# Reordered key tiles, half output-projection tiles and a float32 norm on ScalarE in an eight-core encoder layer

### Which function is being tuned?

```python
h = x @ w_in
qa, ka, va, qb, kb, vb = jnp.split(h, np.cumsum(IN_SPLITS)[:-1], axis=-1)
ya = diff_attention(rope(qa), rope(ka), va, lam_vecs, lambda_init, subln_g)   # 4 heads, chunk-causal
yb = chunk_rel_attention(qb, kb, vb, rel_bias)    # 8 heads of 64, own chunk and 8 before, bias by distance
x = layer_norm(alpha * x + concat(ya, yb) @ w_o, ln1_g, ln1_b)
x = layer_norm(alpha * x + memory_cross_attention(x, mem, w_mq, w_mk, w_mv, w_mo), ln2_g, ln2_b)
x = layer_norm(alpha * x + jnp.square(jax.nn.relu(x @ w_up)) @ w_down, ln3_g, ln3_b)

# inside: a chunk is 64 tokens
a = softmax(q1 k1) - lam * softmax(q2 k2)                # diff attention, keys up to the own chunk
s = jnp.where(valid, s + bias, NEG_INF); p = softmax(s)  # chunk attention, band of 9 chunks
y = (x - mu) * rsqrt(var + 1e-5) * g + b                 # layer_norm over the features, float32
```

### Which lines change?

The numbers of the units stay as they are; the order changes, and so does who does the norm.

- **Key tiles.** In diff attention the diagonal (masked) block of a group comes first, then 0 to g-1; in the chunk stage tiles without and with bias take turns: 4G-4, 4G, 4G-3, 4G+1, 4G-2, 4G+2, 4G-1, 4G+3 (in group 0, where all four have a bias, 0, 3, 1, 2).
- **Half tiles.** The eight `wo` tiles of the chunk stage become sixteen `wh` units of 8 matmuls on one bank, each with its own DVE add of 128 by 512; the statistics follow the second half.
- **Norm.** `ln` leaves DVE only a product of 128 by 4 (minus mean times reciprocal deviation). ACT makes the bfloat16 tile straight from the float32 one (`xn`) and, later and as a pass of its own, the float32 one (`xh`); POOL's `af` waits for `xh`.
- **Order.** The first four `af` move from the chunk stage to behind it. In the cross attention `xn` stands where `ln` stood, and `xh` with `af` later. `vo` of the first tile of a group waits for three of the four `z`, issues twelve of its 16 matmuls and then waits for the fourth. Two `up` units instead of one stand before the last `z`.

```diff
-DIFF_UNITS = [("d", g, h, i) for p in range(4) for h in range(4) for g in DIFF_SEQ[2 * p:2 * p + 2] for i in range(g + 1)]
+DIFF_UNITS = [("d", g, h, i) for p in range(4) for h in range(4) for g in DIFF_SEQ[2 * p:2 * p + 2]
+              for i in [g] + list(range(g))]
 def chunk_kts(G):
-    return list(range(max(0, 4 * G - 4), 4 * G + 4))
+    if G == 0:
+        return [0, 3, 1, 2]
+    return [kt for n in range(4) for kt in (4 * G - 4 + n, 4 * G + n)]
...
-        wo = [(("wo", t), 3.5, behind) for t in range(4 * G, 4 * G + 4)]
+        wo = [(("wh", t, half), 1.75, behind) for t in range(4 * G, 4 * G + 4) for half in range(2)]
-            c += wo + [(("ln", 0, 0), 0.0, 0)] + [(("af", 0, t), 0.0, 0) for t in range(4)]
+            c += wo + [(("ln", 0, 0), 0.0, 0)] + [(("xn", 0, t), 1.0, 0) for t in range(4)]
-            c += wo[:2] + [(("tr", 0, 0, half), 1.0, 0) for half in range(2)] + wo[2:]
+            c += wo[:4] + [(("tr", 0, 0, half), 1.0, 0) for half in range(2)] + wo[4:]
...
-    return o + [f[0] for f in fills[1]] + [("ln", 0, 1)] + [("af", 0, t) for t in range(4, 8)]
+    return o + [f[0] for f in fills[1]]
...
-    o += scores(1, wo[12:13], normal(0, 2) + normal(1, 0) + wo[13:15]) + values_around(1, turn(0, 2)) + wo[15:16]
-    o += scores(2, turn(1, 0), normal(0, 3) + normal(1, 1)) + values_around(2, turn(0, 3))
-    o += scores(3, turn(1, 1) + ups[:1], normal(1, 2)) + values_around(3, turn(1, 2)) + normal(1, 3)
-    return o + ups[1:] + turn(1, 3)
+    o += affine(0, 0) + scores(0, wo[8:9], cast(0, 1) + wo[9:10] + affine(0, 1) + wo[10:12])
+    o += values_around(0, turn(0, 1))
+    o += scores(1, wo[12:13], cast(0, 2) + cast(1, 0) + wo[13:14] + affine(0, 2) + wo[14:15])
+    o += values_around(1, turn(0, 2)) + wo[15:16] + affine(1, 0)
+    o += scores(2, turn(1, 0), cast(0, 3) + cast(1, 1)) + values_around(2, turn(0, 3)) + affine(0, 3) + affine(1, 1)
+    o += scores(3, turn(1, 1) + ups[:2], cast(1, 2)) + values_around(3, turn(1, 2)) + cast(1, 3)
+    return o + ups[2:5] + affine(1, 2) + ups[5:] + turn(1, 3) + affine(1, 3)
...
 # PE, vo
-                        emptied(e, *[("z", G, h) for h in range(4)])
+                        emptied(e, *[("z", G, h) for h in range(3)])
...
+                    for cs in (range(6), range(6, 8)):
+                        if t % 4 == 0 and cs[0] == 6:
+                            emptied(e, ("z", G, 3))
...
 # ACT
-                    for i in range(4):
-                        e.wait_ge(s_xh[ln], 4 * G + i + 1)
-                        e.copy(xn[ln][i], X[4 * G + i]).then_inc(s_xn[ln], 1)
+                elif k == "xn":
...
+                    e.activation(xn[ln][t % 4], X[t], AF.Identity, scale=rstd[:, ln, t:t + 1],
+                                 bias=nmr[:, ln, t:t + 1]).then_inc(s_xn[ln], 1)
+                elif k == "xh":
...
+                    e.activation(X[t], X[t], AF.Identity, scale=rstd[:, ln, t:t + 1],
+                                 bias=nmr[:, ln, t:t + 1]).then_inc(s_xh[ln], 1)
...
 # DVE
+                elif k == "wh":
...
+                    empties(e.scalar_tensor_tensor(X[t][:, hs], X[t][:, hs], ALPHA, PS[b], ALU.mult, ALU.add), it)
+                    if half == 1:
+                        emptied(e, ("wh", t, 0), it)
+                        stats(0, t)
...
-                    for t in range(4 * G, 4 * G + 4):
-                        e.tensor_scalar(X[t], X[t], mv[:, ln, t, 0:1], rstd[:, ln, t:t + 1], ALU.subtract,
-                                        ALU.mult).then_inc(s_xh[ln], 1)
+                    e.scalar_tensor_tensor(nmr[:, ln, 4 * G:4 * G + 4], mv[:, ln, 4 * G:4 * G + 4, 0], -1.0,
+                                           rstd[:, ln, 4 * G:4 * G + 4], ALU.mult, ALU.mult).then_inc(s_nmr[ln], 1)
```

More of the change, by code:

```diff
@@ L509, in build_program @@
         s_rstd = [sem(f"ln_rstd{i}") for i in range(2)]
+        s_nmr = [sem(f"ln_shift{i}") for i in range(2)]
         s_xh = [sem(f"ln_unit{i}") for i in range(2)]
@@ L633, in affine @@
             def affine(ln, t):
-                e.wait_ge(s_xn[ln], t + 1)
+                e.wait_ge(s_xh[ln], t + 1)
                 if t == 0:
@@ L848, in _ @@
                     done(chain(PS[b], [(VT[:, 2 * h + r, mt * 128:(mt + 1) * 128], w[:, 2 * h + r, :]) for r in range(2)]), it)
+                elif k == "wh":
+                    t, half = it[1:]
+                    G = t // 4
+                    if t % 4 == 0 and half == 0:
+                        emptied(e, ("dt", 2 * G), ("dt", 2 * G + 1), *[("ct", G, hp) for hp in range(4)])
+                    b = claim(it)
+                    done(chain(PS[b], [(YC(c, t * 128, (t + 1) * 128), wcols(14 + half)[:, c, :]) for c in range(KC)]), it)
                 elif k == "wo":
```

35 lines of the change are left out of this document (24 added, 11 removed).

### What did one profiled run look like?

How to read it: one execution, slowest core, us unless ns; L and a number is a source line. 1 busy time by engine, 2 the same in 40 slices (tenths; PEclk the granted TensorE clock), 3 DMA queues, 4 the chain that set the end, 5 groups by cost and what they waited for, 6 DMA issues and landing times.

```text
span 1265.6 us, 19235 instructions; the slowest of 8 cores (1261.0 to 1265.6 us)
## 1 busy us (share of the span) xinstructions
PE 1068.8 (84%) x6810; PEld 548.3 (43%) x6912; DVE 634.7 (50%) x953; ACT 471.0 (37%) x639; POOL 311.3 (25%) x252
## 2 busy tenths in 40 slices
PE   3999888889876674566898768999999999999994
PEld 1444554555653332233443434444444444444441
DVE  2445235364635644334476775883333333333897
ACT  3442655555654434344514254430022012002442
POOL 3446000000110003200503957850000000000577
PEclk9999999999989676667799789999999999999998
DMA  9905211020776620000300041214044040402122
GB/s 144 190 1 81 55 18 17 2 34 1 94 108 121 160 54 1 1 1 2 100 1 1 1 67 30 38 34 67 1 67 60 8 66 1 67 1 34 67 84 116
DMA packets 40811, 63.13 MB, mean 50 GB/s; under 512 B 2192, under 2 KB 28176, under 8 KB 40720
## 3 DMA queue, kind: packets, MB, share of 16 engines
q0 software_dynamic: 31760, 38.28, 21.0%
q1 hardware_dynamic: 8960, 23.63, 5.4%
HBM read 89.68 MB, written 8.39 MB: 77 GB/s over the span
## 4 chain that ended last, share of the span: by engine, by line
PE 71%; DVE 13%; issue 7%; ACT 6%; POOL 2%; DMA 1%; DVEq 1%; ACTq 0%; POOLq 0%
PE psall L696 61%; PE psall L783 3%; DVE arena L1299 2%; PE psall L755 2%; ACT arena L987 2%; ACT arena L993 2%; DVE psall L1231 2%; PE psall L763 1%; PE psall L702 1%; DVE arena L1292 1%; DMA arena<-x 1%; PE psall L795 1%; PE psall L869 1%; DVE arena L1140 1%; POOL arena L637 1%
## 5 line engine op out<-in xcount | busy, mean ns | idle before, releaser
L696 PE MATMUL psall<-arena 128*128 128x512 bf16 (+1 forms) x3738 | 843.3, 382 | 46.9 <-DVE arena L1318 8.6
L696 PEld LDWEIGHTS psall<-arena 128*128 128x128 bf16 x3840 | 375.8, 100 | 487.4 <-issue 86.6
L1043 ACT ACTIVATE arena<-psall 128x1024 f32<-128x1024 f32 x64 | 65.4, 1024 | 304.2 <-PE psall L696 294.7
L987 ACT ACTIVATE arena<-psall 128x1024 bf16<-128x1024 f32 (+1 forms) x144 | 131.4, 975 | 82.8 <-PE psall L755 82.7
L1324 DVE TENSOR_TENSOR arena<-arena 128x1024 bf16<-128x1024 f32 x64 | 99.8, 1569 | 109.3 <-ACT arena L1043 109.3
L993 ACT ACTIVATE arena<-psall 128x1024 bf16<-128x1024 f32 (+3 forms) x112 | 74.9, 702 | 89.1 <-DVE psall L1231 77.8
L637 POOL TENSOR_TENSOR arena<-arena 128x1024 f32<-128x1024 f32 x32 | 80.1, 2504 | 99.7 <-ACT arena L1016 99.7
L783 PE MATMUL psall<-arena 128*128 128x129 bf16 x1088 | 79.8, 223 | 20.3 <-POOL arena L664 9.6
L1349 DVE TENSOR_TENSOR arena<-arena,psall 128x1024 f32<-128x1024 f32 x47 | 57.3, 1219 | 71.1 <-PE psall L696 71.1
L783 PEld LDWEIGHTS psall<-arena 128*128 128x128 bf16 x1088 | 67.5, 99 | 40.4 <-issue 34.1
L639 POOL TENSOR_TENSOR arena<-arena 128x1024 f32<-128x1024 f32 x32 | 80.0, 2499 | 4.9 <-POOL arena L637 0.4
(11 more groups left out here) (115 smaller groups left out, 743.8 us busy)
## 6 DMA issues: line engine op xcount, KB each, us to landing
arena<-x SPq DMA_DIRECT2D x4, 2048.0 KB, 15.6
arena<-w_up POOLq DMA_DIRECT2D x8, 1024.0 KB, 13.1
arena<-w_down POOLq DMA_DIRECT2D x8, 1024.0 KB, 11.1
out<-arena SPq DMA_DIRECT2D x15, 512.0 KB, 2.6
arena<-w_in POOLq DMA_DIRECT2D x6, 1024.0 KB, 11.8
arena<-x POOLq DMA_DIRECT2D x16, 256.0 KB, 20.3
arena<-lnp SPq DMA_DIRECT2D x3, 1024.0 KB, 11.0
arena<-arena SPq DMA_DIRECT2D x32, 64.0 KB, 6.2
```

The source lines that it names most:

```text
L696: i = e.matmul(out, lhs, rhs, start=n == 0, stop=n == len(pairs) - 1)
L987: empties(e.activation(p[:, :, 0:w], pspair(b)[:, :, 0:w], AF.Exp, scale=0.125), it)
L1043: empties(e.activation(rl[n % 2].rearrange("p (t n) -> p t n", t=2), pspair(b), AF.Relu), it)
```

### How long did it take before?

| | us |
|---|---|
| time, median of 3 runs | 1266.07 (1265.47 to 1266.79) |
| the profiled execution's own time | 1267.16 |
| its span on the slowest core | 1265.6 |
| spans of the eight cores | 1261.0 to 1265.6 |
| PE busy | 1068.8 (84%) |
| DVE, ACT, POOL busy | 634.7, 471.0, 311.3 |

### What happened to the run time?

Run time went down by 3.2%.

The kernel after takes **1225.3 us** (1224.82 to 1226.53) where the one before took 1266.07: a ratio of 0.9679, 95% interval 0.9662 to 0.9696. The forecast was 1210, with a range of 1192 to 1230. The profiled execution took 1225.08 us and has a span of 1223.5, against 1265.6 before: 42.1 us, where the sum of the prediction had 57.

What follows compares the result with a forecast made beforehand. The prediction took PE, with 71% of the chain of waits, to bound the kernel by how it is fed, DVE second. It summed 1267.2 - 18.5 - 9 - 7 - 22.5 = 1210 us, range 1192 to 1230.

Steps and rivals of the forecast that it cites:

- part 1: Chunk stage: moving `af` out ends the 21.65 us mask wait, ACT's norm passes cost 2.5; net -18.5 us.
- part 2: Chunk stage: half tiles save 12 us, the new order of key tiles loses 3; together -9 us.
- part 3: Diff stage: with the diagonal first, most of 9.6 us of mask waits go; -7 us.
- part 4: Cross attention: norm off DVE cuts PE's waits from 25.3 to 6.3 us, clock gives 3.5; together -22.5 us.
- rival A: Chunk stage gives nothing beyond the stall: biased-tile chain and low-clock halves eat the gain; 1228 us, chance 0.15.
- B: Cross attention: new waits behind DVE's small norm product, 3 us at four joints, return 12 us; 1222 us, chance 0.14.
- C: Clock rises with the long waits gone, in chunk stage and cross attention; 1195 us, chance 0.12.
- D: Slower: opening units of the diff stage break PE's work and it gets the low clock; chance 0.02.
- E: Passes on POOL or ACT meet another wait as long as the 21.65 us stall; 1228 us, chance 0.01.

Runs made afterwards that it cites:

- e6: The kernel after with key tiles in rising order and whole `wo` tiles instead of halves: 1216.7 us, ratio 0.9613 to the kernel before.
- e2: The kernel after with key tiles in rising order again, half tiles kept: 1207.4 us, ratio 0.9499 to the kernel before.
- e1: The kernel after with whole `wo` tiles put back, key tiles still in turn: 1231.2 us, ratio 0.9685 to the kernel before.
- e5: The kernel before with only the first four `af` and the norm of group 1 moved behind the chunk stage: 1256.3 us, ratio 0.9925.
- e8: The kernel after with every score product of the chunk stage issued twice: 1220.5 us, ratio 0.9638 to the kernel before.
- e9: e2 with every score product of the chunk stage issued twice: 1209.9 us, ratio 0.9511 to the kernel before.
- e10: e9 with eight float32 ACT passes of the cross attention moved from ahead of `S`(3,0) to behind three `up` units: 1208.3 us, ratio 0.9493.

### Why was the prediction right, and where not?

The time lies inside the range, but 15 us above the forecast and outside the 1201 to 1219 that had most of the chance. Four of the five terms came within 2.5 us of what was measured. One missed by 14, and that the range still holds the time is due to its upper end, which two rivals set.

| term of the sum | forecast | read from | measured |
|---|---|---|---|
| part 1, stall and norm in the chunk stage | -18.5 | before to e6 | -20.9 |
| part 2, halves | -12 | e6 to e2 | -10.9 |
| part 2, key tiles in turn | +3 | e2 to after (with whole tiles, e6 to e1: +12.6) | **+16.9** |
| part 3, diagonal first | -7 | before to after, diff | -6.1 |
| part 4, cross attention | -22.5 | before to after | -22.2 |

**What bounds it.** Right: PE is fed better where 97 us were idle, and the MLP stayed, 431.4 against 431.8.

**Part 1** held, and was a little too careful. No mask wait above 0.9 is left. The 32 tiles that it leaves to POOL are 150 us at two passes of 2.34 each, not 155; nothing hangs on that. Its price of a bfloat16 pass was too low: `xn` takes ACT 1231 ns where the cast took 1044, as the group of the cross attention shows, together with the float32 pass, which came as read:

```profile
L1040 ACT ACTIVATE arena<-arena 128x1024 bf16<-128x1024 f32 x28 | 32.5, 1231 | 10.9 <-DVE arena L1337 8.1 <-PE psall L918 2.8
L1045 ACT ACTIVATE arena<-arena 128x1024 f32<-128x1024 f32 x26 | 30.1, 1231 | 0.0
```

What it gave no value is DVE freed of four passes: up to 3.9 us by e5 and e6.

**Part 2 is the step that failed**, and in it one term: "with rounding up 0.25 x 12 groups = 3 lost" for the new pairing. The runs show 12.6 with whole tiles and 16.9 with halves. That figure came from the spacing in a group without `wo`, and there it holds. Such a group takes 583.82-575.63 = 8.19 us in the kernel after, from one `ct` to the next, and 566.47-558.03 = 8.44 in e2. The loss lies in other groups, and the prediction did not look at the pairing there:

| stretch, from one `ct` to the next | after | e2 |
|---|---|---|
| start of the stage to the last `ct` ahead of the halves | 433.68-395.80 = 37.9 | 431.60-396.00 = 35.6 |
| four halves | 452.86-433.68 = 19.2 | 447.57-431.60 = 16.0 |
| two halves | 479.95-467.33 = 12.6 | 474.39-460.98 = 13.4 |
| two halves | 516.00-503.08 = 12.9 | 506.56-496.20 = 10.4 |
| two halves and a half of `tr` | 550.03-533.00 = 17.0 | 536.32-523.73 = 12.6 |
| one half | 562.57-550.03 = 12.5 | 547.75-536.32 = 11.4 |
| one half | 575.63-562.57 = 13.1 | 558.03-547.75 = 10.3 |

Some of the `ct` rows of the kernel after:

```profile
533.00 0.59 PE L712 MATMUL psall<-arena 128*128 128x128 bf16 x4 [3.37 <-ACT arena L1055]
...
550.03 0.38 PE L712 MATMUL psall<-arena 128*128 128x128 bf16 x4
562.57 0.45 PE L712 MATMUL psall<-arena 128*128 128x128 bf16 x4
575.63 0.38 PE L712 MATMUL psall<-arena 128*128 128x128 bf16 x4
583.82 0.61 PE L712 MATMUL psall<-arena 128*128 128x128 bf16 x4
```

The same miss seen per block: 2.3 us per half was the middle of two bounds. It fits rising key tiles (2.42). In turn it is 3.11, beyond the upper bound of 2.7 but within the price of a half at the low clock throughout. Sixteen times the difference of 0.8 is 13 us of PE time, but most of it is not time of the stage: with clocks nearly alike (e8 and e9) the order still costs 10 to 13 us. So what the term lacked is first the waiting, 10.0 us more for exponentials with whole tiles (e1 and e6), and only then the 4 to 7 us that come on top where halves meet the low clock. That the waiting comes from the chain of biased tiles in one pair of banks is argued, as in rival A; no run had the tiles take turns with the biased ones spread over both pairs.

A second effect was not seen at all: `V` of a group's start waits for a division (L1286) that stands on DVE behind add and statistics of a second half. Timeline of DVE, kernel after:

```profile
571.33 0.69 DVE L1318 SCALAR_TENSOR_TENSOR arena<-arena,psall 128x512 f32<-128x512 f32 x1 [2.89 <-PE psall L706]
...
574.13 0.69 DVE L1286 TENSOR_TENSOR arena<-psall,arena 128x512 bf16<-128x512 f32 x1
```

and PE behind it:

```profile
575.18 0.53 PE L805 MATMUL psall<-arena 128*128 128x65 bf16 x10 [2.83 <-DVE arena L1286]
```

The slow half (3.59 us from 567.57) makes that chain late. This wait is 7.6 us here and 7.4 in e2, but 1.5 and 3.4 with whole tiles (e1 and e6), so some 4 to 6 us of it are a price of the halves, inside the 6.6 and 10.9 that they give.

**Part 3** held in size. Mask waits of 2.0 remain. The opening unit "has to wait for DVE's combination anyway", and that wait grew by 3.7, which the sum did not have; 1.8 us less of waits for exponentials made up for a part.

**Part 4** held. PE's waits went from 25.3 to 9.4 in sum where 6.3 were forecast. Of the two `z` waits 2.2 and 1.43 are left, for 2.5 and 2.3; the new one for `S`(3,0) is 2.22 for 1.5; waits of `tr` and `vo` for ACT and DVE, 0.2 to 1.2 each, were not in the sum. The clock went from 0.93 to 0.98, and PE's busy time fell by 4.5 us, where 3.5 were forecast; the stage as a whole gave 22.2. In e5 four float32 passes took DVE 2.98 us with POOL idle, 0.75 each, and 11.18 beside POOL's, 2.8 each; one takes ACT 1.23. The Trainium skill (Perfetto Trace Analysis, Optimizing Scalar/DVE Operations) says that DVE is the faster where one of its performance modes is available, and that moving work to ScalarE may pay where DVE is saturated. The trace agrees as far as it goes: alone DVE was faster, 0.75 against 1.23, though no row shows in which mode, and the move paid with DVE busy 154.5 of 222 us, as its passes stood ahead of adds that PE waited for.

**The rivals.** A came nearest (1228), and by what it named: longer waits for exponentials in turn (10.0 us with whole tiles) and halves at the low clock. It held part 3 too low and named as its worst for part 2 +4, where +6.0 came (+16.9 less 10.9); part 1's surplus covers that. It had 0.15, too little beside 0.56, for a stage whose clock of 0.66 stood in the rows. B's waits appeared as 1 us each, not 3. C and D did not come: the clock of the diff stage is 0.96 in both kernels over the same stretch. E fell with the mask wait.

**Faster than both kernels** are e2 (1207.4) and e10 (1208.3), 0.9499 and 0.9493 of before with overlapping intervals. The simplest of them is the changed kernel with the key tiles left in rising order. A late `affine` on top of e2 without the doubled scores was not run.

### What carries over to other kernels?

Cost two reorderings together where one decides how the other's work is cut: evening the load per pair of units looked free in the late groups without fills and cost 12.6 us over the stage with whole tiles as fills, 16.9 with halves. Where PE's granted clock in a stage is well below full, price a short block of matmuls at the low level first, and test with redundant matmuls what the clock costs. A block that runs longer is not yet time lost: compare the orders at the same clock before the clock is blamed. When a queue's blockage is removed, name what stands second in every queue that the waiting engine depends on: in e5, where the norm stays on DVE, the gain from the stall shrinks from 17 to 10 us.

### What did the runs show of the hardware?

- 224 added matmuls made the kernel faster, 1220.5 against 1225.3, and PE's busy time in that stage smaller, 133.5 against 135.2 us.
- Eight matmuls of 128 by 512 took 1.90 or 3.60 us in the same stage of the same execution.
- A float32 pass of DVE over 128 by 1024 took 0.75 us with POOL idle and 2.8 beside POOL in the same execution (four in 2.98 and in 11.18 us, e5); POOL's own passes took 2.6 to 2.8 there instead of 2.34. ACT took 1.23 for bfloat16 and float32 output alike.
- With the same program the cores of one execution fall into groups some 5 us apart in the chunk stage (190.7 to 196.4 in the kernel after), where before all eight lay within 0.5 (209.2 to 209.7). The core at 190.7 shows a higher clock over the span than the others (0.945 against 0.929 to 0.937), and between a core at 194.3 and one at 195.8 the last half differs, 1.90 against 3.59 us; why a core meets the one or the other is open.
